# Up projection of a hybrid decoder layer: order of the wide and the narrow products inside a half

### What is the reference?

```python
h = h + jnp.concatenate([o_gla, o_moba.astype(x.dtype)], axis=-1) @ w_out[i]

f = rms_norm(h, g_ffn[i]) @ w_up[i]
h = h + jnp.square(jax.nn.relu(f)) @ w_down[i]
```

### What does the change do?

Inside `up_half` the one loop over the column tiles becomes two: first the eight 512-column products with `w_hi`, then the eight 256-column products with `w_lo`. The wait for `lo_done`, which stood ahead of the whole half, now stands between them, and a wait for `hi_done` with the same count stands ahead of the half. The number and the shapes of the products are the same.

```diff
-            def up_half(v, j, up0_read=None):
+            def up_half(v, j, count, up0_read=None):
 
                 wh, wl = halfmat(w_hi, v, 2), halfmat(w_lo, v, 2)
+                pe.wait_ge(hi_done, count)
                 for nt in range(NW // P):
                     if up0_read and nt == 2:
                         pe.wait_ge(*up0_read)
-                    u = slice(nt * P, (nt + 1) * P)
                     for k in range(2):
-                        nc.tensor.matmul(ps[:, nt, :], wh[:, k, u], act_hl[:, 2 * j + k, :, :], start=j == 0 and k == 0, stop=False)
+                        nc.tensor.matmul(ps[:, nt, :], wh[:, k, nt * P:(nt + 1) * P], act_hl[:, 2 * j + k, :, :],
+                                         start=j == 0 and k == 0, stop=False)
+                pe.wait_ge(lo_done, count)
+                for nt in range(NW // P):
                     for k in range(2):
-                        mm = nc.tensor.matmul(ps[:, nt, 0:SEQ], wl[:, k, u], act_hi[:, 2 * j + k, :], start=False, stop=j == 3 and k == 1)
+                        mm = nc.tensor.matmul(ps[:, nt, 0:SEQ], wl[:, k, nt * P:(nt + 1) * P], act_hi[:, 2 * j + k, :],
+                                              start=False, stop=j == 3 and k == 1)
                 mm.then_inc(half_used, 1)
...
                 for j in range(4):
-                    pe.wait_ge(lo_done, LOOP_HALVES * g + (H_LOOP + j + 1 - LOOP_HALVES))
-                    up_half(H_LOOP + j, j, (relu_done, 2) if first and j == 0 else None)
+                    up_half(H_LOOP + j, j, LOOP_HALVES * g + (H_LOOP + j + 1 - LOOP_HALVES),
+                            (relu_done, 2) if first and j == 0 else None)
```

### What does the profiler show before the change?

How to read it: one execution, slowest core, us unless ns; L and a number is a source line. 1 busy time by engine, 2 the same in 40 slices (tenths; PEclk the granted TensorE clock), 3 DMA queues, 4 the chain that set the end, 5 groups by cost and what they waited for, 6 DMA issues and landing times.

```text
span 332.0 us, 4702 instructions
## 1 busy us (share of the span) xinstructions
PE 324.1 (98%) x1687; PEld 272.0 (82%) x1687; DVE 222.2 (67%) x318; ACT 182.9 (55%) x258; POOL 23.8 (7%) x33
## 2 busy tenths in 40 slices
PE   6999999999999999999999999999999999999994
PEld 3788888887888889988888888888888888888883
DVE  2788899576885488767547565575465655756853
ACT  3695965578555637645553555355535553645841
POOL 4033540000710000000000000000000000000000
PEclk9999999999999999999999999999999999999999
DMA  7798676743425363765655656657556566560012
GB/s 258 235 393 278 192 246 183 259 134 102 156 84 182 116 182 136 239 197 160 220 196 169 212 190 183 196 157 220 192 177 202 190 191 190 169 204 11 0 44 84
DMA packets 27326, 59.13 MB, mean 178 GB/s; under 512 B 3448, under 2 KB 4528, under 8 KB 27312
## 3 DMA queue, kind: packets, MB, share of 16 engines
q1 hardware_dynamic: 27296, 58.93, 55.2%
q10 hardware_dynamic: 16, 0.00, 0.0%
HBM read 57.88 MB, written 1.05 MB: 178 GB/s over the span
## 4 chain that ended last, share of the span: by engine, by line
PE 96%; DMA 2%; ACT 0%; DVE 0%; SPq 0%; issue 0%; DVEq 0%
PE ps L979 19%; PE ps L983 19%; PE ps L980 19%; PE ps L1247 16%; PE ps L1249 8%; PE ps L1226 4%; PE ps L1001 3%; DMA w_raw<-in_w_in 2%; PE ps L1007 1%; PE ps L1316 1%; PE ps L1315 1%; PE ps L1314 1%; PE ps L1160 1%; PE ps L1084 1%; PE ps L1109 1%; PE ps L1207 1%
## 5 line engine op out<-in xcount | busy, mean ns | idle before, releaser
L863 DVE TENSOR_TENSOR w_lo<-w_raw,w_hi 128x1024 fp32r<-128x1024 f32 x56 | 68.5, 1224 | 57.3 <-ACT w_hi L514 57.1
L514 ACT ACTIVATE w_hi<-w_raw 128x1024 fp32r<-128x1024 f32 x56 | 59.3, 1061 | 75.2 <-PE ps L1249 40.2
L560 DVE TENSOR_TENSOR w_lo<-w_raw,w_hi 128x1024 fp32r<-128x1024 f32 x50 | 62.7, 1264 | 27.6 <-ACT w_hi L305 27.4
L305 ACT ACTIVATE w_hi<-w_raw 128x1024 fp32r<-128x1024 f32 x50 | 52.6, 1058 | 36.1 <-PE ps L983 32.6
L1247 PE MATMUL ps<-act_hl,w_hi 128*128 128x512 f32 x224 | 70.3, 395 | 0.0
L979 PE MATMUL ps<-w_hi,mix_hi 128*128 128x512 f32 x160 | 62.5, 391 | 0.0
L980 PE MATMUL ps<-w_lo,mix_hi 128*128 128x512 f32 x160 | 62.3, 389 | 0.0
L1249 PEld LDWEIGHTS ps<-act_hl,w_lo 128*128 128x128 f32 x224 | 42.1, 188 | 9.9
L983 PE MATMUL ps<-w_hi,mix_lo 128*128 128x512 f32 x160 | 49.9, 389 | 0.0
L1249 PE MATMUL ps<-act_hl,w_lo 128*128 128x256 f32 x224 | 44.0, 278 | 0.0
L979 PE MATMUL ps<-w_hi,act_hl 128*128 128x512 f32 x108 | 43.7, 404 | 0.0
(11 more groups left out here) (223 smaller groups left out, 331.2 us busy)
## 6 DMA issues: line engine op xcount, KB each, us to landing
w_raw<-in_w_up SPq DMA_DIRECT2D x32, 512.0 KB, 4.3
w_raw<-in_w_down SPq DMA_DIRECT2D x32, 512.0 KB, 4.3
w_raw<-in_w_in SPq DMA_DIRECT2D x24, 512.0 KB, 5.5
w_raw<-in_w_out SPq DMA_DIRECT2D x8, 512.0 KB, 3.4
w_raw<-in_w_ple_gate SPq DMA_DIRECT2D x8, 512.0 KB, 4.3
h<-in_x SPq DMA_DIRECT2D x2, 512.0 KB, 3.7
w_raw<-in_w_ple_proj SPq DMA_DIRECT2D x2, 512.0 KB, 4.3
out<-z SPq DMA_DIRECT2D x3, 256.0 KB, 2.0
```

Source lines behind the costliest of these rows:

```text
L305: nc.scalar.activation(w_hi[:, v % PAIRS, :], w_raw[:, v % RAW, :], ACT.Copy).then_inc(hi_done, 1)
L514: nc.scalar.activation(w_hi[:, v % PAIRS, :], w_raw[:, v % RAW, :], ACT.Copy).then_inc(hi_done, 1)
L560: nc.vector.tensor_tensor(w_lo[:, v % PAIRS, :], w_raw[:, v % RAW, :], w_hi[:, v % PAIRS, :].bitcast(F32), ALU.subtract).then_inc(lo_done, 1)
L863: nc.vector.tensor_tensor(w_lo[:, v % PAIRS, :], w_raw[:, v % RAW, :], w_hi[:, v % PAIRS, :].bitcast(F32), ALU.subtract).then_inc(lo_done, 1)
```

### How long did it take before?

| | before |
|---|---|
| median of 3 runs | 333.47 us |
| profiled execution | 333.71 us, span 332.0 us |
| PE busy | 324.1 us (98%) |
| PEld busy | 272.0 us (82%) |
| DVE busy | 222.2 us (67%) |
| ACT busy | 182.9 us (55%) |
| granted TensorE clock, mean | 1.0 |
| chain that ended last | PE 96%, DMA 2% |
| of it, line 1247 (512 columns) and line 1249 (256 columns) | 16% and 8% |

### What was expected?

The prediction took TensorE, busy for 98% of the span, to bound the kernel. A faster rate of products (-0.4 us) and one wait in group 1 (+0.45 us) summed to nothing: 333.5 us, range 332.7 to 334.5 us.

### Did it help?

The kernel needs nearly the same time, 0.22% more.

The changed kernel takes 334.43 us (median of 16 runs, 333.92 to 335.03) against 333.57 us before (median of 16 runs taken with them, 333.25 to 334.23). The ratio is 1.0022, with a 95% interval from 1.0015 to 1.0029: slower by 0.5 to 1.0 us. The range of 332.7 to 334.5 us holds the time. The likeliest case of the forecast, within 0.2%, is missed by a little; the interval reaches to both sides of 0.2%.

A forecast was written before the change was run, and what follows sets the result against it.

The forecast's parts named there:

- The likeliest case of the forecast: Whole kernel: time within 0.2% of the kernel before, chance 0.57.
- TensorE bounds the stage: Where the change acts: TensorE busy for 98% of the span, the chain that ended last 96% PE.
- a later wait for the low part buys nothing: Up projection: no PE row has a wait ahead, so low parts are always there in time; gain nothing.
- The wait in group 1: Third column tile, group 1: TensorE arrives at 139.43 us, before ScalarE has read banks 2 and 3; stands about 0.4 to 0.5 us.
- The rate: 28 up halves: sorted by width, 2.78 us each against 2.79 us; about 0.4 us less in all.
- The strongest way to slower: 28 up halves: two waits each show as gaps behind short products, 1.4 us; with group 1's wait about 335 us.
- the forecast sum of nothing: Whole kernel: -0.4 us for the rate plus 0.45 us for the wait in group 1, giving 333.5 us.
- The chance for slower by over 0.2%: Whole kernel: chance 0.25, beside 0.18 for faster by over 0.2% and 0.57 for within 0.2%.

### Why was the prediction nearly right, and which step failed?

The feed-forward part goes in groups of 512 hidden columns; in each group the up projection is four halves, each with eight wide products (512 columns) and eight narrow ones (256 columns), and four steps of the down projection follow, all wide. Groups 1 to 7 have 28 such halves. The main cause of the measured outcome is one stall of TensorE in the first half of group 1. There the narrow products used to fill nearly all of the time in which ScalarE still read banks 2 and 3, the result of group 0. Sorted, TensorE reaches bank 2 after four wide products and stands. That half takes 3.326 us instead of 2.833, 0.49 of the 0.67 us that the traces show between the first up product of group 1 and the last down product of group 7. With only that half sorted, the stage was 0.49 us longer than before. With everything sorted but that half, 0.18 us longer. With all halves sorted two tiles at a time, so that TensorE came to bank 2 after ScalarE's read, the half took 2.847 us.

Point by point:

- That TensorE bounds the stage, and that a later wait for the low part buys nothing, was right. The old order of products, with one wait for the high part ahead of the half and one for the low part behind its first two wide products, took 154.261 us for the stage, exactly as before. The low parts were written 3.3 us or more ahead of the half that uses them.
- The wait in group 1 was forecast at 0.4 to 0.5 us, and the half grew by 0.49 us. The mechanism was right. Its two ends were read from the trace of before: ScalarE's read ends at 139.81 us there, and four wide products of 0.227 us end at 139.43 us. These leave 0.38 us, and two smaller parts stood in no term. One is the restart. From the fifth wide product to the sixth pass 0.335 us, against 0.227 us for wide ones in a steady run; the weight load of the fifth starts only with that product, at 139.85 us. The Trainium skill, "TensorE: Matmul & The Clock Gate", section "LDWEIGHTS (loading the stationary operand)", puts a load at the number of its columns divided by 1.2, in ns, an estimate of 107 ns for 128 columns. The trace's 0.335 - 0.227 = 0.108 us agrees with a load that nothing hid, and so do the starts of the two loads behind the stall, 0.108 us apart, but no run here measured one load by itself. The other part goes the opposite way: the order of before had lost 0.05 us at the same place (2.833 us against 2.787 for the halves after it), where the weight load for bank 2 also started only after ScalarE's read, at 139.86 us. Against a sorted half without the stall (2.793 us) the full cost is 0.53 us; against the first half of before, 0.49 us. The forecast named neither part, so that its size fits owes something to luck.
- The rate was the step that failed. It was forecast at 0.4 us less (28 x (4 x 0.697 - 2.776) is 0.34), from a sum that let each wide product take 0.227 us and each narrow one 0.120 us in any order. Measured were 0.18 us more. In steady runs the two figures hold, but not at the seam, where one shape follows the other. Behind a run of eight narrow products, the first five wide ones start 233, 236, 228, 233 and 230 ns apart before they settle at 227. That is 25 ns for each seam (1160 - 5 x 227). The same slow start appears in the first down products behind the up projection, and makes each such stretch 17 ns longer than before, where two narrow products stood ahead of it and only the first two down products were slow (233 and 230 ns). In the old order every pair of wide products but the first of a group is slow (230 to 236 ns each), but the two narrow products behind it take 112 to 120 ns and pay back part of it. So a sorted half takes 2.793 us where the sum gave 2.78, and the old one 2.787. The price of one tile in the old order, 0.697 us, was read rightly, and the difference to the sum was the seams, which sorting makes fewer but longer.
- The strongest way to slower was that the two waits of each half would show as gaps behind short products, for 1.4 us and a time of about 335 us. That did not happen. The new order with the single old wait has the same halves (2.766 and 2.793 us) as the full change.

So the forecast sum of nothing became +0.67 us: +0.49 for the stall as forecast, and +0.18 in place of -0.4 for the rate. The time stayed inside the range by the range's width, 0.07 us below its upper end, and not by the sum. The chance for slower by over 0.2% was given as 0.25, and the ratio of 1.0022 falls just there, with an interval that reaches below it.

What stays open is why wide products are slow behind narrow ones. The granted clock is 1.0 of its full 2.4 GHz in the whole stage, so it isn't the clock. Nor is it a wait: sorted two tiles at a time, the wide products for the second pair of tiles have none ahead of them in the later groups and take 0.93 us for four, against 0.91 us behind wide ones. Weight loads start 0.11 to 0.23 us ahead of their product, inside the one before, in all orders, and the records do not show how much of a load a narrow product hides. Open too is a scatter of up to 0.02 us in the first half of group 1 between kernels with the same order there (3.326 and 3.340 us, 2.833 and 2.852 us).

### What carries over to other kernels?

Before products are regrouped by shape, look for the one place where the order of before happened to cover another engine's read of the buffer that comes next; that place alone can cost more than all repetitions give. Look there at the weight load as well as at the product, as the wait holds both. Where an engine is busy for 98% and no wait stands ahead of the products, as here, moving waits bought nothing, and only the distance from start to start counted. That distance is to be read at the seams between shapes too, not only within runs of one shape, and a gain of a few ns for each half is not to be counted on from averages of steady runs.

### What did the runs show of the hardware?

- A semaphore wait of TensorE that was met 3.3 us or more ahead is free in a full stream: with 28 waits more, in the old order, the stage took 154.261 us, as without them.
- A wait that is met only as TensorE comes to it is not free: in the order of before ScalarE's read of bank 2 ended 0.10 us ahead of the first product into it, but that product's weight load, 0.11 us ahead at the tile before, started only 0.05 us ahead, and the half took 2.833 us instead of 2.787. In all seven traces that load starts 1.34 us after the half's start, 0.05 us behind the end of ScalarE's read, in every order of the products.
- A product's distance to the next depends on what ran ahead. Wide ones take 227 ns in steady runs and 228 to 236 ns for about five products behind eight narrow ones. Behind two narrow ones the first two down products took 233 and 230 ns, the rest 227. Narrow ones take 113 and 119 ns as the first two behind eight wide ones and 120 ns from the third on.
- The alternation of four wide and four narrow products is the slowest order of the three: 2.807 us for a half, against 2.787 for two and two and 2.793 for eight and eight. Four wide products take 0.93 us in it, as in two and two, where eight and eight has 0.92; four narrow ones take 0.47 us, where two and two has 0.46.
- A stall costs more than the time stood still: 0.108 us more at the restart, and 0.114 us in the kernel with the new order and the single old wait.
